# Normalising the attention outputs instead of the probabilities, by a row of reciprocals made on TensorE

### What does this kernel compute?

```python
s = einsum('bdnqhe,bdnkhe->bdnhqk', qb, kb) * HEAD_DIM ** -0.5   # masked with -inf
lse = logsumexp(s, axis=-1)
p = exp(s - lse[..., None])
o = einsum('bdnhqk,bdnkhe->bdnqhe', p, vb)
w = softmax(stack(lses, axis=-1), axis=-1)                       # over the 3 groups
o = einsum('bshg,bshge->bshe', w, stack(outs, axis=3))
```

### What does the change do?

The exponentials are turned and multiplied with the values as they are. VectorE scales the identity's rows by the reciprocal sums, which gives a diagonal matrix for each head; TensorE multiplies 64 columns of ones with it, so that every channel's partition gets the row of reciprocals, beside the output in the same PSUM bank. VectorE copies that row, multiplies the output by it, and splits the product as before. VectorE now takes the next unit's maxima ahead of this unit's reciprocals, and stores outputs one unit behind instead of two; ScalarE takes its copies and exponentials alternately. The load of the norm's vectors into `gb` waits for the last store, since `scaled` lies there.

```diff
--- before.py
+++ after.py
@@ -140,6 +140,8 @@
         masked = [mask2[:, 0, :], mask2[:, 1, :], res[:, 0, 0:NG * SEQ], res[:, 1, 0:NG * SEQ]]
         probT2 = view(2 * NG * SEQ).rearrange("p (b n) -> p b n", b=2)
         probT = [probT2[:, 0, :], probT2[:, 1, :], gb[:, 0, 0:NG * SEQ], gb[:, 1, 0:NG * SEQ]]
+        diag = [res[:, n // 2, NG * SEQ + n % 2 * P:NG * SEQ + (n % 2 + 1) * P] for n in range(4)]
+        scaled = [gb[:, n, NG * SEQ:NG * SEQ + P] for n in range(2)]
         atth = parts[:, 0, 0:H // 2 * SEQ].rearrange("p (c t) -> p c t", c=H // 2)
         attl = parts[:, 1, 0:H // 2 * SEQ].rearrange("p (c t) -> p c t", c=H // 2)
 
@@ -194,7 +196,7 @@
         sc_ps = sem("sc_ps")
         max_ok = sem("max_ok")
         exp_ok = sem("exp_ok")
-        prob_ok = sem("prob_ok")
+        diag_ok = sem("diag_ok")
         pT_ps, pT_ok = sem("pT_ps"), sem("pT_ok")
         o_ps, o_ok = sem("o_ps"), sem("o_ok")
         log_ps, rank_ps = sem("log_ps"), sem("rank_ps")
@@ -380,7 +382,7 @@
                 if n:
                     pool.wait_ge(norm_ok, HALF * TT * n)
                 if n == 2:
-                    pool.wait_ge(o_ps, H // 2 * TT)
+                    pool.wait_ge(o_ok, H // 2 * TT)
                 for v, vec in enumerate((ln_g, ln_b)):
                     pool.dma_start(gb[:, v, :], vec[n // 2, n % 2:n % 2 + 1, :].to_broadcast([P, D])).then_inc(gb_in, 16)
 
@@ -568,7 +570,7 @@
 
             def turn_probs(n):
                 w = units[n // 2][1] + 1
-                pe.wait_ge(prob_ok, n + 1)
+                pe.wait_ge(exp_ok, n + 1)
                 if n >= 1:
                     pe.wait_ge(pT_ok, n)
                 for m in range(NG * w):
@@ -590,8 +592,13 @@
                             last = pe.matmul(ps[HD * h:HD * h + HD, 6 + m % 2, 0:P], val[:, k, c:c + HD],
                                              probT[(2 * m + h) % 4][:, j * P:(j + 1) * P], start=(j == 0),
                                              stop=(j == NG * w - 1))
+                pe.wait_ge(diag_ok, 2 * m + 2)
+                for h in range(2):
+                    last = pe.matmul(ps[HD * h:HD * h + HD, 6 + m % 2, P:2 * P], ones[:, 0:HD], diag[(2 * m + h) % 4],
+                                     start=True, stop=True)
                 last.then_inc(o_ps, 1)
 
+            pe.wait_ge(const_set, 2)
             pe.wait_ge(kq_ok, NG * 2)
             scores(0)
             values(1, NG - 1)
@@ -846,7 +853,6 @@
             for m in range(TT * H // 2):
                 for h in range(2):
                     copy_probs(2 * m + h)
-                for h in range(2):
                     if m + 1 < TT * H // 2:
                         exp_unit(2 * m + 2 + h)
             round_piece(expert_w, 0)
@@ -1092,21 +1098,24 @@
                                                     op0=ALU.add, op1=ALU.max, accum_out=soft[:, n % 4, 0:1]))
                 dve.tensor_scalar(soft[:, n % 4, 1:2], soft[:, n % 4, 0:1], -SCALE, None, ALU.mult).then_inc(max_ok, 1)
 
-            def divide(n):
-                w = NG * ((n // 2 % 2) + 1) * P
+            def denominator(n):
+
+                if n >= 4:
+                    dve.wait_ge(o_ps, n // 2 - 1)
                 dve.wait_ge(exp_ok, n + 1)
                 chain.link(dve.reciprocal(soft[:, n % 4, 3:4], soft[:, n % 4, 2:3]))
-                dve.tensor_scalar(masked[n % 4][:, 0:w], masked[n % 4][:, 0:w], soft[:, n % 4, 3:4], None,
-                                  ALU.mult).then_inc(prob_ok, 1)
+                dve.tensor_scalar(diag[n % 4], ident, soft[:, n % 4, 3:4], None, ALU.mult).then_inc(diag_ok, 1)
 
             def keep_outputs(m):
 
                 dve.wait_ge(o_ps, m + 1)
                 t = m % TT
                 c = slice(t * P, (t + 1) * P)
-                src = ps[:, 6 + m % 2, 0:P]
-                chain.link(dve.tensor_copy(atth[:, m // TT, c], src))
-                dve.tensor_tensor(attl[:, m // TT, c], src, atth[:, m // TT, c].bitcast(F32), ALU.subtract).then_inc(o_ok, 1)
+                chain.link(dve.tensor_copy(scaled[m % 2], ps[:, 6 + m % 2, P:2 * P]))
+                chain.link(dve.tensor_tensor(scaled[m % 2], ps[:, 6 + m % 2, 0:P], scaled[m % 2], ALU.mult))
+                chain.link(dve.tensor_copy(atth[:, m // TT, c], scaled[m % 2]))
+                dve.tensor_tensor(attl[:, m // TT, c], scaled[m % 2], atth[:, m // TT, c].bitcast(F32),
+                                  ALU.subtract).then_inc(o_ok, 1)
 
             dve.wait_ge(mask_in, 16)
             maximum(0)
@@ -1114,14 +1123,13 @@
             keep_values(NG - 1)
             for m in range(H // 2 * TT):
                 for h in range(2):
-                    divide(2 * m + h)
-                for h in range(2):
                     if m + 1 < H // 2 * TT:
                         maximum(2 * m + 2 + h)
-                if m >= 2:
-                    keep_outputs(m - 2)
-            for m in range(H // 2 * TT - 2, H // 2 * TT):
-                keep_outputs(m)
+                for h in range(2):
+                    denominator(2 * m + h)
+                if m >= 1:
+                    keep_outputs(m - 1)
+            keep_outputs(H // 2 * TT - 1)
             rest_piece(expert_w, 0)
             residual(2, att_o.done(2))
```

### What did one profiled run look like?

How to read it: one execution, slowest core, us unless ns; L and a number is a source line. 1 busy time by engine, 2 the same in 40 slices (tenths; PEclk the granted TensorE clock), 3 DMA queues, 4 the chain that set the end, 5 groups by cost and what they waited for, 6 DMA issues and landing times.

```text
span 1502.3 us, 18710 instructions
## 1 busy us (share of the span) xinstructions
PE 1455.2 (97%) x7868; PEld 1239.5 (83%) x7868; DVE 1155.2 (77%) x849; ACT 905.7 (60%) x653; POOL 7.0 (0%) x16
## 2 busy tenths in 40 slices
PE   8999999999977999999999999999999999999995
PEld 7979999989955788888888888888888888888884
DVE  4675545564476788888898898888888889888887
ACT  4334343334453577677767677767777777776773
POOL 1000000000000000000000000000000000000000
PEclk9999999999998999999999999999999999999998
DMA  9645565545513699999999999999999999999991
GB/s 320 232 164 171 194 195 169 195 145 192 178 47 113 243 356 378 332 365 369 336 352 368 373 333 359 372 333 363 376 332 354 376 352 345 354 377 325 369 376 39
DMA packets 207044, 432.74 MB, mean 288 GB/s; under 512 B 6764, under 2 KB 54276, under 8 KB 206964
## 3 DMA queue, kind: packets, MB, share of 16 engines
q1 hardware_dynamic: 205668, 427.01, 79.6%
q0 software_dynamic: 1296, 4.62, 0.9%
HBM read 430.55 MB, written 1.05 MB: 287 GB/s over the span
## 4 chain that ended last, share of the span: by engine, by line
PE 91%; DVE 5%; ACT 1%; issue 1%; DMA 1%; DVEq 0%; SPq 0%; POOL 0%; ACTq 0%; POOLq 0%
PE ps L406 28%; PE ps L408 28%; PE ps L407 28%; PE ps L634 2%; PE ps L662 2%; PE ps L575 1%; DVE tok L962 1%; DVE stats L945 1%; DVE tok L957 1%; DMA raw<-in_a_w_in_dram 1%; PE ps L642 0%; PE ps L643 0%; PE ps L590 0%; DVE wl L927 0%; DVE arena L1022 0%
## 5 line engine op out<-in xcount | busy, mean ns | idle before, releaser
L927 DVE TENSOR_TENSOR wl<-raw,wh 128x2048 fp32r<-128x2048 f32 x357 | 815.3, 2290 | 245.6 <-ACT wh L743 244.5
L743 ACT CAST wh<-raw 128x2048 fp32r<-128x2048 f32 x357 | 682.2, 1914 | 337.4 <-PE ps L408 333.6
L406 PE MATMUL ps<-wh,parts 128*128 128x512 f32 x1480 | 584.5, 395 | 2.3 <-DVE parts L1030 0.9
L408 PE MATMUL ps<-wh,parts 128*128 128x512 f32 x1480 | 577.7, 390 | 0.0
L407 PE MATMUL ps<-wl,parts 128*128 128x512 f32 x1480 | 576.3, 389 | 0.0
L406 PEld LDWEIGHTS ps<-wh,parts 128*128 128x128 f32 x1480 | 278.0, 188 | 62.4 <-issue 3.2
L408 PEld LDWEIGHTS ps<-wh,parts 128*128 128x128 f32 x1480 | 277.7, 188 | 59.4
L407 PEld LDWEIGHTS ps<-wl,parts 128*128 128x128 f32 x1480 | 278.2, 188 | 55.4
L406 PE MATMUL ps<-chh,wh 128*128 128x256 f32 x736 | 210.2, 286 | 4.2 <-DVE wl L927 3.8
L407 PE MATMUL ps<-chl,wh 128*128 128x256 f32 x736 | 209.7, 285 | 0.0
L408 PE MATMUL ps<-chh,wl 128*128 128x256 f32 x736 | 209.6, 285 | 0.0
(11 more groups left out here) (139 smaller groups left out, 580.6 us busy)
## 6 DMA issues: line engine op xcount, KB each, us to landing
raw<-in_moe_w_gate_dram SPq DMA_DIRECT2D x104, 1024.0 KB, 6.8
raw<-in_moe_w_up_dram SPq DMA_DIRECT2D x96, 1024.0 KB, 6.9
raw<-in_moe_w_down_dram SPq DMA_DIRECT2D x88, 1024.0 KB, 6.3
arena<-in_moe_w_down_dram SPq DMA_DIRECT2D x24, 1024.0 KB, 6.4
arena<-in_moe_w_up_dram SPq DMA_DIRECT2D x16, 1024.0 KB, 6.6
raw<-in_a_w_in_dram SPq DMA_DIRECT2D x12, 1024.0 KB, 12.9
raw<-in_kv_w_dram SPq DMA_DIRECT2D x12, 1024.0 KB, 5.1
raw<-in_ffn_w_gate_dram SPq DMA_DIRECT2D x11, 1024.0 KB, 5.4
```

The costliest lines, as they stand in the source:

```text
L406: pe.matmul(out, sh, mh, start=start, stop=False)
L408: return pe.matmul(out, sl, mh, start=False, stop=stop)
L743: act.copy(wh[:, phase.split(k), :], phase.raw(k)).then_inc(high_ok, 1)
L927: dve.tensor_tensor(wl[:, s, :], phase.raw(k), wh[:, s, :].bitcast(F32), ALU.subtract).then_inc(low_ok, 1)
```

### How fast was the old version?

| quantity | value |
|---|---|
| median of 3 runs | 1506.11 us (1505.78 to 1508.06) |
| the profiled execution's own time | 1503.92 us |
| its span in the profile | 1502.3 us |
| TensorE busy | 1455.2 us (97%) |
| VectorE busy | 1155.2 us (77%) |
| ScalarE busy | 905.7 us (60%) |
| mean granted TensorE clock | 0.989 |

### What was predicted before the run?

The prediction took attention's round trip through the division as the bound, VectorE as the next limit. Four periods shortened by 1.65 us save 6.6, less 0.6 for the late load: 6.0 us, giving 1500.1 us, range 1497.6 to 1503.6.

### Faster or slower?

Change in run time: -0.37%.

The changed kernel takes 1499.7 us (1499.43 to 1501.51, 6 runs) against 1505.92 us before (1504.31 to 1508.06, 6 runs). The ratio is 0.9963, 95% interval 0.995 to 0.9976, which is 5.6 us less (3.6 to 7.5); the two medians themselves lie 6.2 us apart. A repetition gave 1500.62 us (7 runs) against 1504.69 (10 runs), ratio 0.9973 (0.9962 to 0.9985), 4.1 us between the medians. The profiled execution took 1499.52 us, its span is 1497.9 us.

What follows compares the result with a forecast made beforehand.

Steps and rivals of the forecast that it cites:

- The main cause: Attention: the round trip from exponential to next maximum bounds the 9.68 us period; taking the division off lets TensorE turn right after ScalarE.
- VectorE becomes the limit, at 7.9 to 8.0 us a period, and TensorE, with 0.25 us more, stays below.: Attention period: VectorE's 7.58 us loses 2.08 of products, gains 1.16 and 1.20, about 7.9; TensorE's four small matmuls add 0.25.
- The four new products of a period: Attention, TensorE: four small matmuls more per period, some 0.25 us, leaving TensorE below VectorE.
- The waits between dependent steps: Attention, VectorE: waits between dependent steps lift the period from about 7.9 to 8.0 us.
- The period falls by 1.65 us.: Attention: the period of two units, one narrow and one wide, falls from 9.68 us by about 1.65 us.
- Four such periods, 6.6 us.: Attention: eight units make four periods, which together save 6.6 us.
- The late load of the norm's vectors gives back 0.6 us.: End of attention: the load starts after the last unit's longer store; the residual waited 3.30 us on it, 0.6 comes back.
- Behind attention the gain reaches the end whole.: After attention: the weights' ring is full in both kernels and TensorE is the limit, so all 6.0 us reach the end.

### Why was the prediction right, and where it was not?

The prediction was 1500.1 us, 6.0 less than before; 1499.7 us were measured, and 1500.6 in a repetition, which is 4.1 to 6.2 us less by the medians. The main cause is the one it named: the division has left the way from the exponentials to TensorE, and with it, in the reordered streams, TensorE's waits. A period of two attention units fell from 9.68 to 7.63 us, and the output projection started 6.40 us earlier (452.54 instead of 458.94). Two runs with half of the change each show what belongs to which part. The new order alone, with the division kept, took 1522.04 us, 17 us more than the kernel before, part of it by a lower clock. The scaled outputs alone, in the old order, had a period of 8.58 us, 1.10 less than before, and took 1503.91 us, which isn't clear of no change. The order brings the other 0.95 us of the period, only once the division is gone. So both parts are needed for the measured time, and the division's leaving is what the rest hangs on.

Step by step:

- *VectorE becomes the limit, at 7.9 to 8.0 us a period, and TensorE, with 0.25 us more, stays below.* This step failed. TensorE is the limit: it was busy for 7.63 of 7.63 us. With 0.4 us of VectorE's work taken away (one reciprocal for two heads) the period stayed at 7.63 us; with the product of ones doubled it rose to 8.08 (one execution each). Both sizes were off. The four new products of a period were taken at 0.25 us, which is what four instructions of the output product took before (1.53 us for 24, 0.064 each); in the trace each of the four is two instructions, and doing them once more cost 0.45. VectorE's work was taken to grow by 0.3 to 0.4 us, from the 7.58 us (9.68 less its waits) of before; it is 7.5 us now (7.63 less a wait of 0.14). The waits between dependent steps, taken at 0.1 us in all, are 0.03 to 0.04 us each within a store (its four steps from 433.71 to 434.90). Neighbouring steps overlap: a reciprocal with its diagonal product repeats every 0.40 us, though the two last 0.16 and 0.29 (in the changed kernel the diagonal product runs from 433.11 to 433.40, the next reciprocal starts at 433.31).
- *The period falls by 1.65 us.* It fell by 2.05, which follows from the step above.
- *Four such periods, 6.6 us.* From the first wide turn to the last there are only three periods: 29.04 us before, 22.76 after, 6.28 less. The first wide turn came 0.90 us earlier, and from the last one to the projection it took 6.62 instead of 5.84 us, 0.78 more, as the last unit has the longer store and the extra products. Together 6.40 us. That this is so near to 6.6 is luck: a count that was too high and a saving that was too small made up for each other.
- *The late load of the norm's vectors gives back 0.6 us.* The mechanism was right, the size was not. In the profiles the first residual lost 0.98 us (5.42 of the 6.40 us left), and with the load put ahead of the last store again the kernel took 1498.48 us against 1500.62 beside it, so the late load costs 2.1 us. Beyond the later start, the late loads also took longer from issue to use (5.4 to 6.3 us from the second issue to the residual, against 5.1 to 5.2 for the early ones).
- *Behind attention the gain reaches the end whole.* It held only from the end of the first gather on: from there to the end of the program the profiles have 1007.2 us before and 1006.9 after. From the start of the projection to the end of that gather it took 36.1 us before, 38.4 us in the changed kernel, 38.7 us in its repetition, and 35.9 us with the load early again. TensorE was idle for 4.7 us of this stage in both (474 to 495 us before, 468 to 492 after), and its granted clock was at 0.50 from 475.9 to 493.0 us before, from 469.8 to 490.3 us after, 3.4 us longer, so that the first gather took 6.71 instead of 5.40 us. In the repetition the gather took 5.26 us, but the clock had fallen once more already at 465 us. So two executions of one kernel took 6.71 and 5.26 us for the same gather of 32 instructions.

The terms that were measured don't add up to 6.0 us: the projection started 6.40 us earlier and some 2.0 us of it were lost behind, so the spans of the two profiles differ by 4.4 us, as the medians of the repetition do by 4.1. Both medians lie in the stated range, 1497.6 to 1503.6 us, but that the first lies within 0.4 us of the forecast is in part luck: the medians of the kernel before lay at 1505.92, 1505.03 and 1504.69 us, those of the changed one at 1499.7 and 1500.62.

What the late load costs has two parts in the profiles. Of the 2.3 and 2.6 us that the changed kernel and its repetition lost up to the end of the gather, 0.98 and 1.43 us are the residual's longer wait for the load; the rest goes with the granted clock, which came back later within the gather in the one and fell earlier in the other. Why it did isn't shown by a run of its own.

### What carries over to other kernels?

Normalising after the second product takes a pass over the probabilities off the chain between exponential and TensorE, and is worth more than its work: here VectorE's busy time hardly changed (7.13 to 7.00 us a period), and TensorE's waits went. It paid only together with the order that it allows: 1.1 us without the new order, 4.1 to 6.2 with it. Before calling an engine the next limit, add up the others' busy time in the same period: TensorE's 7.45 us of before plus the forecast 0.25 was 7.70, just under VectorE's 7.9, and with 0.45 for the new products the two are level. And when a scratch tile is put into a buffer that a load waits for, look at what that load releases: this one cost 2.1 of the 6.2 us that the kernel with the early load gained.

### What did the runs show of the hardware?

- The product of ones and a diagonal (L597, 128x64 by 128x128 in float32) is two instructions in the trace: 32 in the changed kernel for 16 in the code. The turns of a 128x128 block, in float32 too, are one each (L577, x6 for six blocks). Eight instructions more of the product in a full TensorE stream cost 0.45 us, 0.056 us each.
- Inside the attention TensorE's granted clock fell to 0.50 four times with the new order alone, first at 422.4 us, 0.8 us after an idle time of 2.85 us had ended, and it was at 0.50 from 424 to 430 us. Idle times near that length also passed without a fall: one of 2.91 us in the same run (ahead of 467.72), with the clock at 1.00 from 456.6 us to the end of the attention, and one of 2.35 us in the kernel before (ahead of 453.10), where it was 1.00 from 415 to 459 us. What made it fall isn't shown.
- Behind the attention the clock fell 17.0 to 17.3 us after the start of the projection in five profiles and 12.6 to 13.7 us after it in three, once (the changed kernel repeated) with no idle time of TensorE above 1.92 us between that start and the fall. In all eight it rose again 3.0 to 6.1 us into the gather.
- A cast of 128x128 took VectorE 284 ns from PSUM (before) and 226 ns from SBUF (after), 58 ns less; a copy from PSUM took 286 ns. One size can't tell whether the difference is a rate or a fixed cost.
